# Gathering expert rows per head in whole batches, in place of u and v rows in turn

### What is the reference?

```
q = (xc @ w_query).reshape(PEER_CHUNK, PEER_HEADS, 2, PEER_D_HALF)
sc = jnp.einsum('chpd,hpnd->chpn', q, sub_keys).astype(jnp.float32)
s1, i1 = lax.top_k(sc[:, :, 0], PEER_TOPK)
s2, i2 = lax.top_k(sc[:, :, 1], PEER_TOPK)
...
best, pos = lax.top_k(cand, PEER_TOPK)
experts = jnp.take_along_axis(cand_idx, pos, axis=-1)
g = jax.nn.softmax(best, axis=-1)
u_sel = u[experts]
v_sel = v[experts]
h = jax.nn.gelu(jnp.einsum('cd,chkd->chk', xc, u_sel), approximate=False)
act = (h.astype(jnp.float32) * g).astype(v_sel.dtype)
return jnp.einsum('chk,chkd->cd', act, v_sel)
```

### What does the change do?

All gathers of a head go out in one batch: POOL issues the 32 u gathers of head i, then the 32 v gathers of head i - 1, and after the last head the 32 v gathers of head 7. The rings keep their 8 and 6 places, and the number of gathers, dot products and matmuls stays. DVE now routes two heads ahead (route(0) and route(1) first, then for each head the 32 dots, the route of head i + 2, and after it the weights of both halves in one instruction). ACT does gate_exp two heads ahead, one gelu per head in place of two, and 32 diagonals behind it. On PE only the writing of the loop changes, not the order of its matmuls.

```diff
@@ gpsimd @@
-            for u in range(UNITS + 1):
-                if u < UNITS and u % HALVES == 0:
-                    pool.wait_ge(expert_ready, u // HALVES + 1)
-                for s in range(TOPK):
-                    if u < UNITS:
-                        gather_u(u * TOPK + s)
-                    if u:
-                        gather_v((u - 1) * TOPK + s)
+            for i in range(PEER_HEADS):
+                pool.wait_ge(expert_ready, i + 1)
+                for n in range(i * PAIRS, (i + 1) * PAIRS):
+                    gather_u(n)
+                if i:
+                    for n in range((i - 1) * PAIRS, i * PAIRS):
+                        gather_v(n)
+            for n in range(GATHERS - PAIRS, GATHERS):
+                gather_v(n)
@@ scalar @@
-                act.wait_ge(u_used, (u + 1) * TOPK)
-                act.activation(h_gelu[:, i, h, :], h_dot[:, i, h, :], ACT.Gelu).then_inc(gelu_done, 1)
+                act.wait_ge(u_used, (i + 1) * PAIRS)
+                act.activation(h_gelu[:, i, :, :], h_dot[:, i, :, :], ACT.Gelu).then_inc(gelu_done, 1)
...
             gate_exp(0)
-            for u in range(UNITS):
-                gelu(u)
-                act.wait_ge(act_ready, u + 1)
-                for n in range(u * TOPK, (u + 1) * TOPK):
+            gate_exp(1)
+            for i in range(PEER_HEADS):
+                gelu(i)
+                if i + 2 < PEER_HEADS:
+                    gate_exp(i + 2)
+                act.wait_ge(act_ready, i + 1)
+                for n in range(i * PAIRS, (i + 1) * PAIRS):
                     diagonal(n)
-                if u % HALVES == 0 and u // HALVES + 1 < PEER_HEADS:
-                    gate_exp(u // HALVES + 1)
@@ vector @@
-                dve.wait_ge(gelu_done, u + 1)
-                dve.tensor_tensor(act_w[:, i, h, :], h_gelu[:, i, h, :], gate[:, i % 2, h, :], ALU.mult).then_inc(act_ready, 1)
+                dve.wait_ge(gelu_done, i + 1)
+                dve.tensor_tensor(act_w[:, i, :, :], h_gelu[:, i, :, :], gate[:, i % 2, :, :], ALU.mult).then_inc(act_ready, 1)
             dve.wait_ge(iota_ready, 1)
             route(0)
+            route(1)
             dve.wait_ge(xg_ready, HALVES)
-            for u in range(UNITS):
-                dots(u)
-                weights(u)
-                if u % HALVES == 0 and u // HALVES + 1 < PEER_HEADS:
-                    route(u // HALVES + 1)
+            for i in range(PEER_HEADS):
+                dots(i)
+                if i + 2 < PEER_HEADS:
+                    route(i + 2)
+                weights(i)
@@ tensor @@
-            for u in range(UNITS):
-                h = u % HALVES
-                for n in range(u * TOPK, (u + 1) * TOPK):
+            for n in range(GATHERS):
+                h = n % PAIRS // TOPK
```

More of the change, by code:

```diff
@@ L61 @@
 GATHERS = PEER_HEADS * PAIRS
-UNITS = PEER_HEADS * HALVES
 G1, G2, GQK, GSUB = 0, 8, 16, 20
@@ L569, in scores_evac @@
                    .then_inc(scores_ready, 1)
-            def query_evac(hp):
+            for hp in range(HP):
                 act.wait_ge(query_done, hp + 1)
@@ L575, in query_evac @@
                 act.activation(qT[:, hp % 2, :], ps[2 + hp % 2][:, 0:SEQ], ACT.Copy).then_inc(query_ready, 1)
-            for hp in range(HP):
-                query_evac(hp)
                 if hp == 0:
@@ L588, in gate_exp, with gelu @@
                 act.activation(gexp[:, :, i, :], gexp[:, :, i, :], ACT.Exp).then_inc(gexp_done, 1)
-            def gelu(u):
-                i, h = divmod(u, HALVES)
-                act.wait_ge(u_used, (u + 1) * TOPK)
-                act.activation(h_gelu[:, i, h, :], h_dot[:, i, h, :], ACT.Gelu).then_inc(gelu_done, 1)
+            def gelu(i):
+                act.wait_ge(u_used, (i + 1) * PAIRS)
+                act.activation(h_gelu[:, i, :, :], h_dot[:, i, :, :], ACT.Gelu).then_inc(gelu_done, 1)
             def diagonal(n):
@@ L896, in route, with dots @@
                                   ALU.subtract).then_inc(gexp_in, 1)
[L898 to L902, removed]
+            def dots(i):
+                for n in range(i * PAIRS, (i + 1) * PAIRS):
+                    h, s = divmod(n % PAIRS, TOPK)
                     dve.wait_ge(u_landed[n % U_RING], 16 * (n // U_RING + 1))
@@ L907, in dots, with weights @@
                        .then_inc(u_used, 1)
[L909 to L917, removed]
-                dve.wait_ge(gelu_done, u + 1)
-                dve.tensor_tensor(act_w[:, i, h, :], h_gelu[:, i, h, :], gate[:, i % 2, h, :], ALU.mult).then_inc(act_ready, 1)
+            def weights(i):
+                dve.wait_ge(gexp_done, i + 1)
+                link(dve.tensor_reduce(gsum[:, 0, i, :], gexp[:, :, i, :], AX.X, ALU.add))
+                link(dve.reciprocal(gsum[:, 1, i, :], gsum[:, 0, i, :]))
+                link(dve.tensor_tensor(gate[:, i % 2, :, :], gexp[:, :, i, :],
+                                       gsum[:, 1, i, :].unsqueeze(2).to_broadcast([P, HALVES, TOPK]), ALU.mult))
+                dve.wait_ge(gelu_done, i + 1)
+                dve.tensor_tensor(act_w[:, i, :, :], h_gelu[:, i, :, :], gate[:, i % 2, :, :], ALU.mult).then_inc(act_ready, 1)
             dve.wait_ge(iota_ready, 1)
             route(0)
+            route(1)
             dve.wait_ge(xg_ready, HALVES)
-            for u in range(UNITS):
-                dots(u)
-                weights(u)
-                if u % HALVES == 0 and u // HALVES + 1 < PEER_HEADS:
-                    route(u // HALVES + 1)
+            for i in range(PEER_HEADS):
[3 more added lines that the diff above has]
+                weights(i)
             dve.wait_ge(v_used, GATHERS)
@@ L1167, in _ @@
             key_scores(HP - 1)
-            for u in range(UNITS):
-                h = u % HALVES
-                for n in range(u * TOPK, (u + 1) * TOPK):
[L1172 to L1178, removed]
+            for n in range(GATHERS):
+                h = n % PAIRS // TOPK
+                pe.wait_ge(diag_ready, n + 1)
+                pe.wait_ge(v_landed[n % V_RING], 16 * (n // V_RING + 1))
+                for c in range(2):
+                    ins = mm(ps[4 + 2 * h + c][:, :], diag[:, n % DIAG_RING, :], v_rows[:, n % V_RING, c * COLS:(c + 1) * COLS],
+                             start=False, stop=True, skip_group_check=True)
+                ins.then_inc(v_used, 1)
 _INS = ['x', 'norm1_g', 'w_in', 'moba_qk_norm_g', 'diff_qk_norm_g', 'diff_lambda', 'diff_subln_g', 'w_out', 'norm2_g',
```

### Where does the old version spend its time?

One profiled execution on the slowest core, in us unless ns is written; L12 is line 12 of the kernel. 1 busy time (PEld: TensorE's weight loads), 2 busy tenths in 40 slices (PEclk: granted clock), 3 DMA queues, 4 the chain that ended last, 5 costly groups with the idle time before them and its releaser, 6 DMA issues.

```text
span 900.1 us, 6762 instructions
## 1 busy us (share of the span) xinstructions
PE 701.9 (78%) x2005; PEld 338.8 (38%) x2005; DVE 499.7 (56%) x1224; ACT 222.0 (25%) x504; POOL 564.0 (63%) x535
## 2 busy tenths in 40 slices
PE   5999998997777667776767677777676777777788
PEld 4877787884222222222222222222222222222233
DVE  5577724654644754485449444944493559444420
ACT  6568742123110111021202120212021202111111
POOL 6001000573777777777777777777787777777762
PEclk9999999998799999999999999999999999999999
DMA  8744221795799999999999999999999999999996
GB/s 324 265 163 152 88 67 48 252 399 226 226 389 381 386 355 410 409 409 350 381 380 384 340 409 410 384 361 374 382 357 361 409 410 379 388 409 410 409 378 222
DMA packets 91974, 297.88 MB, mean 331 GB/s; under 512 B 8721, under 2 KB 17058, under 8 KB 91938
## 3 DMA queue, kind: packets, MB, share of 16 engines
q0 software_dynamic: 73728, 268.47, 77.7%
q1 hardware_dynamic: 18210, 28.98, 9.5%
HBM read 296.36 MB, written 1.05 MB: 330 GB/s over the span
## 4 chain that ended last, share of the span: by engine, by line
POOL 33%; PE 27%; DMA 20%; issue 12%; DVE 5%; ACT 2%; SPq 0%; DVEq 0%
DMA v_rows<-in_peer_v_dram,expert 19%; POOL u_rows L361 17%; POOL v_rows L370 16%; PE bank L1175 10%; PE bank L1157 6%; PE bank L957 5%; PE bank L1015 1%; PE bank L1143 1%; DVE w_lo L644 1%; DMA u_rows<-in_peer_u_dram,expert 1%; DVE t_nmax L674 1%; DVE logits L671 1%; DMA x_sb<-in_x_dram 0%; PE bank L942 0%; ACT diag L601 0%
## 5 line engine op out<-in xcount | busy, mean ns | idle before, releaser
L1175 PE MATMUL bank<-v_rows,diag 128*128 128x512 f32 x1024 | 506.9, 623 | 178.7 <-DMA v_rows<-in_peer_v_dram,expert 163.4
L904 DVE CUSTOM_DVE_ANT_0 u_rows<-u_rows,xg 128x1024 f32<-128x1024 f32 x256 | 310.4, 1226 | 283.7 <-DMA u_rows<-in_peer_u_dram,expert 283.4
L1175 PEld LDWEIGHTS bank<-v_rows,diag 128*128 128x128 f32 x1024 | 179.6, 193 | 505.4 <-issue 328.5
L361 POOL DMA_INDIRECT u_rows<-in_peer_u_dram,expert x256 | 269.3, 1052 | 105.1 <-issue 77.5
L370 POOL DMA_INDIRECT v_rows<-in_peer_v_dram,expert x256 | 274.7, 1073 | 94.9 <-issue 53.9
L601 ACT ACTIVATE diag<-ident,act_w 128x128 f32<-128x128 f32 x256 | 90.5, 394 | 273.3 <-PE bank L1175 267.4
L594 ACT ACTIVATE h_gelu<-h_dot 128x16 f32<-128x16 f32 x16 | 3.4, 216 | 282.0 <-DVE h_dot L904 282.0
L1157 PE MATMUL bank<-featT,w_raw 128*128 128x256 f32 x256 | 58.0, 380 | 0.7 <-ACT featT L563 0.4
L1157 PEld LDWEIGHTS bank<-featT,w_raw 128*128 128x128 f32 x256 | 47.4, 190 | 7.0 <-issue 1.3
L279 POOL TENSOR_TENSOR normed<-qk_raw,t_qk_rs 128x512 f32<-128x512 f32 x4 | 4.1, 1043 | 67.8 <-DVE t_qk_rs L740 67.8
L957 PE MATMUL bank<-w_hi,xn_hi 128*128 128x512 f32 x112 | 45.5, 406 | 0.2 <-DVE xn_lo L767 0.2
(11 more groups left out here) (149 smaller groups left out, 407.1 us busy)
## 6 DMA issues: line engine op xcount, KB each, us to landing
w_raw<-in_w_in_dram SPq DMA_DIRECT2D x12, 1024.0 KB, 8.4
w_raw<-in_peer_w_query_dram SPq DMA_DIRECT2D x8, 1024.0 KB, 5.4
w_raw<-in_w_out_dram SPq DMA_DIRECT2D x4, 1024.0 KB, 5.2
u_rows<-in_peer_u_dram,expert POOLq DMA_INDIRECT x256, 6.6
v_rows<-in_peer_v_dram,expert POOLq DMA_INDIRECT x256, 6.6
x_sb<-in_x_dram SPq DMA_DIRECT2D x2, 512.0 KB, 3.7
out_dram<-y_rows SPq DMA_DIRECT2D x2, 512.0 KB, 4.6
g_row<-in_norm_g_dram SPq DMA_DIRECT2D x1, 512.0 KB, 13.4
```

The costliest lines, as they stand in the source:

```text
L361: pool.indirect_dma_start(u_rows[:, n % U_RING, :], None, peer_u[0], bass.IndirectOffsetOnAxis(ap=expert[:, i, h, s:s + 1], axis=0))\
L904: dve.tensor_tensor_reduce(out=u_rows[:, n % U_RING, :], in0=u_rows[:, n % U_RING, :], in1=xg[:, h, :], scale=1.0, scalar=0.0, op0=ALU.mul ...
L1175: ins = mm(ps[4 + 2 * h + c][:, :], diag[:, n % DIAG_RING, :], v_rows[:, n % V_RING, c * COLS:(c + 1) * COLS], start=False, stop=True, ski ...
```

### What were the times without the change?

| what | us |
|---|---|
| median of 3 runs | 914.48 |
| lowest, highest run | 901.89, 915.18 |
| the profiled execution | 901.89 |
| its span, first to last instruction | 900.1 |
| mean granted TensorE clock (1 is 2.4 GHz) | 0.983 |
| DVE busy in L904 | 310.4 |
| PE busy in L1175 | 506.9 |
| POOL busy in L361 and L370 | 269.3 and 274.7 |

### What did the forecast say?

The prediction took the gathers as close to a DMA limit, 1.28 us each. POOL's start at 165.8, first two heads and v batch to 352, six heads at 98 to 940, last v batch and ends to 1009.5, plus 6: 1016 us (965 to 1080).

### What happened to the run time?

Slower: a run takes 8.1% more time than it did.

The changed kernel takes 984.31 us (median of 5 runs, 978.98 to 986.7) against 914.48 of the kernel before. The ratio is 1.081, with a 95% interval of 1.0726 to 1.0894: slower by some 70 us. The profiled execution took 984.35 us, its span is 982.6. They stand next to the 1009.5 and 1007.7 of the prediction's sum.

The account below looks back on a forecast made before the run.

Parts of the forecast that it names:

- What bounds a v batch: V batches: PE sets the pace at 1.72 us per row, so a batch holds POOL for 55 us.
- A u batch: Heads 2 to 7: five issues at 1.24 us, then 27 at 1.35 in a five-gather loop, 42.7 us (41 to 52).
- The overlap by ring places: Between batches: the last 6 v rows (10 us) run on beside the next u batch.
- The first two heads: Dots(0) and dots(1), after uncovered routes: burst of eight rows 9.2 us, then 24 at 2.0 (1.6 to 2.3), 57.2 each.
- The cold start of PE: Start of each v batch: PE's first two rows at about 3.45 us each, not 1.72, 3.5 us per head.
- rival 4: V batches: PE stays at 1.2 GHz longer after a 38 us pause, 3.5 us per head more, 1040 us; within forecast's 0.60.
- What hides the routes: Routes 3 to 7, 11.7 us each, cost nothing during v gathers; DVE's weights finish some 3 us before POOL leaves.
- The median: Added to the sum: 6 us for the median over the profiled run, which was 12.6 before, giving 1016 us.
- Rival 1: U batches: four gathers in the loop, not five or six, 1.6 us each, about 1056 us; chance 0.22.
- Rival 2: Every u batch: DVE and POOL in lockstep at three gathers in the loop, 2.1 us and over, 1138 us; chance 0.10.
- Rival 3: Both batches run at the DMA's 1.28 us per gather, no slower at all, about 860 us; chance 0.03.
- Rival 5: U batches: a dot also waits for POOL's issue, taking turns at 2.39 us per row, some 1203 us; chance 0.02.

Follow-up runs that it names:

- e2: The changed kernel without the second of the two PE products of each v row: 876.67 us, 0.965 of before.
- e5: The changed kernel with POOL switching between u and v after every 8 gathers in place of 32: 976.59 us.
- e9: The changed kernel with POOL switching between u and v after every 4 gathers in place of 32: 893.88 us, 0.994 of before.
- e11: The changed kernel with POOL switching after every 8 gathers and 12 places for v in place of 6: 881.59 us, 0.978 of before.
- e7: The changed kernel with each dot product replaced by a plain sum of the u row, one SBUF input, xg left out: 962.42 us.
- e3: The changed kernel with an unused PE product behind each of the first 30 dots of u batches of heads 1 to 7: 970.94 us.
- e10: The changed kernel, batches of 32, with 12 places for v in place of 6: 950.98 us.
- e12: The kernel before with its route cut into pieces and xg read from PSUM by dots of heads 1 to 7: 867.95 us, 0.964 of before.
- e8: The kernel before with the next head's route cut into pieces, two behind each dot of a head's first half: 892.28 us.

### Why was the prediction right, and where it was off?

**What bounds a v batch: right, its total in part by luck.** V issues stand 1.72 apart by PE, and e2 shows that PE is the cause. That v batches take 55.0 us, as predicted, hides two misses of about 1 us that cancel. PE starts 6.5 to 6.7 us after the first issue and not 5.7, as the first v row does not land after the 5.2 us of the earlier trace rows. The first two rows then take 5.4 to 6.8 us, mean 5.9, and not 6.9.

**A u batch: the size right, the working not.** U batches take 42.3 us on average (42.7 predicted), but not by a loop of five gathers at 1.35. Four of the six take 40.7 to 41.5 us at 1.28 an issue, the low end; the other two take 44.8 and 45.0, with issues of up to 1.99 us among them. Why those two was not opened. That the mean is near the forecast is luck. The distance of two heads is 96.9 us (98).

**The overlap by ring places: right as a mechanism, and underrated.** The prediction took the rings as 6 and 8 rows of head start. e5, e9 and e11 show more: batches that the rings hold (4 in 6 places, 8 in 12) cost nothing against the kernel before, and one that is longer (8 in 6 places) costs nearly as much as one of 32. That a batch of 8 would do with 6 places was my error in between.

**The first two heads: the term that was mis-sized.** The prediction had 2.0 us per dot behind a burst of eight, with ends 1.6 and 2.3; dots(0) took 176.18 to 225.1 us, its last 24 about 1.65 us each, and the last 24 of dots(1) 1.5. V started at 276.88 and not at 297. That is 20 of the 25 us between the sum (1009.5) and the profiled execution (984.35); the 5 others lie in the heads after it. The mechanism, dots that hold up issues, was the stated one, as e7 shows. But the issues did not stay slow: of the 24 that follow the burst of dots(0), from 186.54 to 223.08, eleven last under 1 us. My reading is that wherever a row landed late, DVE's pause let an issue slip in, so that the loop filled up again; no run shows this by itself.

**The cold start of PE: there, and smaller.** 3.5 us per head were taken. e3 gives 13 us in all, 1.9 per head, which also holds what it gains and loses elsewhere; the two first rows by themselves show 2.9 in head 1 and 1.7 to 2.0 in heads 2 to 5. After the longer pause of some 39 us two rows take no more than the 7.5 us that they took after the one of 3.35 (rival 4 falls).

**What hides the routes: right.** DVE's weights are done 2.7 us before POOL's first u issue (some 3 predicted). e10 shows how narrow that is.

**The median.** 6 us were added because the kernel before had its median above its profiled run. After the change the two are 0.04 us apart; the addition was wrong.

**The rivals.** Rival 1, four gathers in the loop, did not come about: five issues went out before the first dot, and the pace was 1.28. Rival 2 is not the rule in any u batch of heads 2 to 7; its mechanism shows in e10. Rival 3 needed PE at 1.28 us per row, which e2 has to halve the products for. Rival 5 falls with dots of 1.22 to 1.23 us beside POOL's issues.

### What carries over to other kernels?

If one in-order engine issues two streams of transfers, each stream's consumer gets its time only while its own batch runs. As long as the ring behind it holds the whole batch, the consumers overlap; where the batch is longer, the issuer waits for the landing and use of rows of its own batch and takes the other stream down with it (894 us with 4, 977 with 8, and 882 with 8 and a ring of 12). Before two streams are separated, time each consumer alone from a stretch in which it is alone, as at the end of this kernel: 1.72 us per v row, against 1.28 of the DMA, gave the pace of every v batch. What a batch pays at its start, a landing and a cold PE, has to be read from a stretch with the queue as full as it will be then.

### What did the runs show of the hardware?

A DVE multiply-and-sum with two SBUF inputs can hold up POOL's issue of an indirect DMA until it is done (up to 1.99 in place of 0.94 us), while DVE itself runs on at 1.22 us. With one input from SBUF (e7), or the second from PSUM (e12), the median u issue takes 0.937 us and none lasts over 0.947 and 1.05 us between 240 and 850 us. I had expected the burst to cost more than it did and had not expected that moving one operand to PSUM would be worth 9 to 24 us (e12 against e8) in a kernel that looked bound by its DMA. And the granted clock matters little in this kernel: from 0.84 to 0.979 over the span (e3) moved the time by 1.4%, as it is low where PE has little to do.
